# A transformer stack on one core: the passages between its sub-blocks rewritten by column halves, without a reciprocal, with shared chunks, four weight slots and no warm-up matmuls

## The chip, the core and the metric

The kernel runs on one core of a Trainium2 chip. TensorE (PE in the profile, with its weight loads as PEld), VectorE (DVE), ScalarE (ACT), GpSimd (POOL) and SyncE (SP) each work through their own list of instructions and meet at semaphores. The weights lie in HBM and come in by DMA that SP issues. The metric is the device time of one execution in microseconds, the median of the runs; less is better.

## The reference

A stack of eight sub-blocks on 272 tokens (16 meta tokens ahead of 256) with 1024 features. Each takes a norm of `h`, projects it up, works on the result, projects it back, norms that and adds it to `h`:

```python
for i in range(DEPTH):                                   # DEPTH = 2
    f1 = swiglu(rmsnorm(h, g[0]), w_gate[i, 0], w_up[i, 0], w_down[i, 0])
    h = h + FFN_RES * rmsnorm(f1, g[1])
    hn = rmsnorm(h, g[2])
    m = neighborhood_attention(hn, ...) if i % 2 == 0 else diff_attention(hn, ...)
    h = h + rmsnorm(m, g[3])
    f2 = swiglu(rmsnorm(h, g[4]), w_gate[i, 1], w_up[i, 1], w_down[i, 1])
    h = h + FFN_RES * rmsnorm(f2, g[5])
x = h[:, N_META:]                                        # then, on 256 tokens:
x = x + rms_norm(mixed(rms_norm(x, g_pre) @ w_in) @ w_out, g_post)
x = x + rms_norm(square(relu(rms_norm(x, g_mlp_pre) @ w_up)) @ w_down, g_mlp_post)
```

`swiglu(x) = (silu(x @ w_gate) * (x @ w_up)) @ w_down` with 2816 hidden features. All of it is in float32.

## The kernel before

**Layout.** `h` is kept feature-major: eight chunks of 128 features on the partitions, 272 (later 256) tokens along the free axis. The sub-blocks are numbered k = 0 to 7: FFN, NA (neighborhood attention), FFN, FFN, DA (differential attention), FFN, MIX (block-sparse attention beside an mLSTM), MLP. Sub-block k has two phases, 2k (up, or the projections of the mixer) and 2k + 1 (down, or out).

**Panels.** A weight matrix is walked through in panels of 256 columns by up to eight chunks of 128 rows. A chunk of a panel is two column halves of three matmuls each, since every float32 operand is split in a high and a low part: `x_hi*w_hi`, `x_lo*w_hi`, `x_hi*w_lo` (lines 554 to 556; `hid_hi` and `hid_lo` in place of `x` in the phase down, `mlp_hi` and `mlp_lo` in the MLP). So a full panel has 48 matmuls. An FFN has 22 panels up and 16 down (four groups of four panels, cut by `FFN_PARTS`, one group for each 256 output features), a mixer 12 and 4, the MLP 16 and 16.

**Weights.** SP loads a panel into one of four `raw` slots. ACT rounds it to `w_hi` (line 1030), DVE takes `w_lo = raw - w_hi` (line 1356), each into one of two slots. `split_ahead` does this two panels ahead: ACT waits until PE is done with the panel two before. The split of a panel comes ahead of the output work of the panel that PE has just finished.

**The passage from k to k + 1.** When the last panel of phase 2k + 1 is done, ACT squares the last two output chunks (`sq`, line 1048), DVE copies them (`y`, line 1457), PE adds the squares over the features with matmuls against ones (`sum_rest`, line 643; the first six chunks were added earlier by `sum_most`, line 628), ACT takes the root (`sd`, line 1064), DVE its reciprocal (`rstd`, line 1361). Then per chunk: `scaled = y * gain * rstd` on DVE (line 1386), `h += scaled` on POOL (line 1987), `x_hi` on ACT (line 1073), `x_lo` on DVE (line 1367), and the matmuls of that chunk in the first panel of phase 2k + 2. Between `sum_rest` and the first of these PE runs 18 matmuls that compute nothing used (`keep_warm`, line 637).

**The norm of the next sub-block** is not waited for by its matmuls: `x` is `h * gain` without the norm, and each output (`z`, line 1416) is multiplied by the reciprocal root afterwards. Its squares are taken by ACT and added by POOL (`sq_sum`, line 1980) under the first panel; `sum_most` runs in the middle of the second panel. The accumulators `acc` are two, used by turns; a panel starts when the panel two before it has been evacuated to `z`, so the third panel is the first that waits for that norm.

**The end.** After the MLP `h` is transposed by PE and copied to `out_rows`, and stored.

## Time and profile before

| | |
|---|---|
| median of 3 runs | 1570.98 us (1570.72 to 1574.1) |
| the profiled execution | 1585.2 us, its span 1583.4 us |
| PE busy | 1507.8 us, 95% of the span |
| DVE busy | 932.1 us, 59% |
| ACT busy | 663.6 us, 42% |
| POOL busy | 168.4 us, 11% |
| granted TensorE clock, mean | 0.972 |

A busy time is the sum over the instructions of an engine in the profiled execution. Shares are of the whole span; what a wait costs has to be read at its place. Where a row ends in brackets, the first number is how long the engine was idle before the instruction, and the name behind the arrow what released it. Where a row has a clock, 1.00 is TensorE at its full level of 2.4 GHz and about 0.5 its lower level of 1.2 GHz.

### The profile page before, as it was taken

The numbers are of one execution on the slowest core, as the hardware profiler recorded it, in microseconds if no ns is written. First come the engines' busy times: TensorE is split into PE (matmuls) and PEld (weight loads), VectorE is DVE, ScalarE is ACT, GpSimd is POOL, SyncE is SP. The second block draws the span as 40 slices with busy tenths as digits, with TensorE's granted clock in tenths as the row PEclk, the third lists the DMA queues.
The fourth block names the chain that finished last, engine by engine and source line by source line (L and its number), as shares of the span: only waits on it lengthen the run. The fifth ranks groups of instructions, "written<-read, shape, count | busy, mean of one in ns | idle before, by whom it ended". The sixth has DMA issues, their size and how long they took to land.

```text
span 1583.4 us, 27814 instructions
## 1 busy us (share of the span) xinstructions
PE 1507.8 (95%) x11580; PEld 1442.1 (91%) x11580; DVE 932.1 (59%) x1114; ACT 663.6 (42%) x827; POOL 168.4 (11%) x183
## 2 busy tenths in 40 slices
PE   6999999999899998999999999899998999999997
PEld 5999999978899998999989968899997987999996
DVE  5665455565765546665455474766546555677544
ACT  4343434444444434444333364444434433444332
POOL 1000029010300003000021000300003010210001
PEclk9999999999999999999999998999999987999998
DMA  7556864403355764554554402365564520355550
GB/s 224 163 184 175 223 195 148 146 29 107 114 179 181 182 195 137 166 179 146 164 170 159 161 1 81 107 187 189 158 196 141 179 81 1 107 162 189 182 186 27
DMA packets 250782, 233.55 MB, mean 147 GB/s; under 512 B 29759, under 2 KB 249844, under 8 KB 250688
## 3 DMA queue, kind: packets, MB, share of 16 engines
q1 hardware_dynamic: 250224, 231.96, 47.2%
q8 instruction: 70, 1.15, 0.3%
q10 hardware_dynamic: 464, 0.25, 0.1%
q14 instruction: 24, 0.20, 0.0%
HBM read 230.99 MB, written 1.12 MB: 147 GB/s over the span
## 4 chain that ended last, share of the span: by engine, by line
PE 84%; DVE 9%; ACT 3%; POOL 2%; issue 1%; DMA 1%; SPq 0%; POOLq 0%; DVEq 0%; ACTq 0%
PE acc L554 24%; PE acc L555 24%; PE acc L556 24%; DVE scaled L1386 3%; DVE rstd L1361 2%; PE aux L637 1%; POOL sq_sum L1980 1%; DVE x_lo L1367 1%; DVE w_lo L1356 1%; ACT w_hi L1030 1%; POOL h L1987 1%; PE acc L787 1%; PE acc L817 1%; PE aux L767 1%; PE aux L808 1%
## 5 line engine op out<-in xcount | busy, mean ns | idle before, releaser
L554 PE MATMUL acc<-x_hi,w_hi 128*128 128x272 f32 (+1 forms) x2432 | 704.2, 290 | 28.8 <-DVE x_lo L1367 19.7
L555 PE MATMUL acc<-x_lo,w_hi 128*128 128x272 f32 (+1 forms) x2432 | 699.7, 288 | 0.0
L556 PE MATMUL acc<-x_hi,w_lo 128*128 128x272 f32 (+1 forms) x2432 | 696.9, 287 | 0.0
L1356 DVE TENSOR_TENSOR w_lo<-raw,w_hi 128x2048 fp32r<-128x2048 f32 (+1 forms) x230 | 487.5, 2120 | 331.3 <-ACT w_hi L1030 331.3
L1030 ACT ACTIVATE w_hi<-raw 128x2048 fp32r<-128x2048 f32 (+1 forms) x230 | 406.0, 1765 | 409.3 <-PE acc L556 409.0
L554 PEld LDWEIGHTS acc<-x_hi,w_hi 128*128 128x128 f32 x2432 | 464.3, 191 | 37.9 <-issue 23.3
L555 PEld LDWEIGHTS acc<-x_lo,w_hi 128*128 128x128 f32 x2432 | 463.0, 190 | 0.4
L556 PEld LDWEIGHTS acc<-x_hi,w_lo 128*128 128x128 f32 x2432 | 463.0, 190 | 0.0
L554 PE MATMUL acc<-hid_hi,w_hi 128*128 128x272 f32 (+1 forms) x704 | 203.6, 289 | 0.3 <-DVE w_lo L1356 0.3
L555 PE MATMUL acc<-hid_lo,w_hi 128*128 128x272 f32 (+1 forms) x704 | 201.5, 286 | 0.0
L556 PE MATMUL acc<-hid_hi,w_lo 128*128 128x272 f32 (+1 forms) x704 | 200.9, 285 | 0.0
L1980 POOL TENSOR_TENSOR sq_sum<-sq_sum,sq 128x544 f32<-128x544 f32 (+1 forms) x40 | 63.7, 1593 | 1128.8 <-ACT sq L1048 1098.9
L554 PEld LDWEIGHTS acc<-hid_hi,w_hi 128*128 128x128 f32 x704 | 132.4, 188 | 1.6 <-DVE w_lo L1356 1.0
L555 PEld LDWEIGHTS acc<-hid_lo,w_hi 128*128 128x128 f32 x704 | 132.6, 188 | 0.1
L556 PEld LDWEIGHTS acc<-hid_hi,w_lo 128*128 128x128 f32 x704 | 132.6, 188 | 0.0
L1416 DVE TENSOR_TENSOR z<-acc,rstd 128x544 f32<-128x544 f32 (+1 forms) x112 | 79.0, 709 | 76.9 <-PE acc L556 76.7
L1331 ACT ACTIVATE hid_hi<-z 128x544 f32 (+3 forms) x44 | 28.7, 652 | 132.3 <-DVE z L1957 132.3
L554 PE MATMUL acc<-mlp_hi,w_hi 128*128 128x256 f32 x256 | 72.6, 284 | 0.0
L556 PE MATMUL acc<-mlp_hi,w_lo 128*128 128x256 f32 x256 | 72.4, 283 | 0.0
L555 PE MATMUL acc<-mlp_lo,w_hi 128*128 128x256 f32 x256 | 72.4, 283 | 0.0
L1987 POOL TENSOR_TENSOR h<-h,scaled 128x272 f32<-128x272 f32 (+1 forms) x60 | 55.2, 933 | 148.4 <-DVE scaled L1386 148.4
L637 PE MATMUL aux<-ones 128*128 128x128 f32 x424 | 60.4, 291 | 3.7 <-DVE neg_max L1560 2.6
(263 smaller groups left out, 1260.1 us busy)
## 6 DMA issues: line engine op xcount, KB each, us to landing
raw<-in_ffn_w_gate SPq DMA_DIRECT2D x44, 1024.0 KB, 5.3
raw<-in_ffn_w_up SPq DMA_DIRECT2D x44, 1024.0 KB, 5.3
raw<-in_ffn_w_down SPq DMA_DIRECT2D x32, 768.0 KB, 4.4
raw<-in_ffn_w_down SPq DMA_DIRECT2D x32, 640.0 KB, 4.3
raw<-in_w_up SPq DMA_DIRECT2D x16, 1024.0 KB, 5.4
raw<-in_w_down SPq DMA_DIRECT2D x16, 1024.0 KB, 5.1
raw<-in_na_w_qkv SPq DMA_DIRECT2D x12, 1024.0 KB, 5.1
raw<-in_da_w_qkv SPq DMA_DIRECT2D x12, 1024.0 KB, 5.1
```

The costliest lines, as they stand in the source:

```text
L554: nc.tensor.matmul(o, wh, xh, start=first, stop=False)
L555: nc.tensor.matmul(o, wh, xl, start=False, stop=False)
L556: return nc.tensor.matmul(o, wl, xh, start=False, stop=last)
L637: nc.tensor.matmul(bank[:, 0:P], ones[:, :], ones[:, :], start=True, stop=True)
L1030: nc.scalar.activation(w_hi[:, (ph.p0 + j) % 2, 0:nk * CW], raw[:, slot, 0:nk * CW], ACT.Copy)\
L1331: nc.scalar.activation(hid_hi[:, bass.ds(i * 4 + (j // 2) * 2, 2), 0:tokens], z[:, u, 1, :, 0:tokens], ACT.Copy).then_inc(hid_hi_ready, 1)
L1356: nc.vector.tensor_tensor(w_lo[:, part, 0:nk * CW], raw[:, slot, 0:nk * CW], w_hi[:, part, 0:nk * CW].bitcast(F32), ALU.subtract).then_inc ...
L1361: nc.vector.reciprocal(rstd[:, event % 2, 0:tokens], sd[:, 0:tokens]).then_inc(rstd_ready, 1)
L1386: nc.vector.scalar_tensor_tensor(out=scaled[:, c % 4, 0:tokens], in0=y[:, c, 0:tokens], scalar=gains[:, g1 + c:g1 + c + 1], in1=rstd[:, 1, ...
L1416: ins = nc.vector.tensor_tensor(dst, src, spread(0, tokens), ALU.mult)
L1980: nc.gpsimd.tensor_tensor(sq_sum[:, :, 0:tokens], sq_sum[:, :, 0:tokens], sq[:, pair % 2, :, 0:tokens], ALU.add).then_inc(sq_added, 1)
L1987: nc.gpsimd.tensor_tensor(h[:, c, 0:tokens], h[:, c, 0:tokens], scaled[:, c % 4, 0:tokens], ALU.add)\
```

## The change

**Column halves.** The last panel of each phase 2k + 1 runs through all its chunks for the first 128 columns and then for the second 128, so that the first of the last two output chunks is squared, scaled by its gain (`y`, line 1522 of the changed kernel) and done while PE computes the second.

**No reciprocal in the passage.** Instead of `h + y * gain / sd`, the passage forms `h * sd + y * gain`, that is `sd` times the new `h`. DVE does it alone (`scale_h`, then `add_y`), POOL's add goes. The next norm does not mind the factor, up to its epsilon, which is scaled too. For k > 0 `unscale_h` multiplies `h` back, as four DVE instructions of two chunks each, later in the sub-block, once the phase has the reciprocal; for k = 0 there is none. At the end the rows are scaled when they are copied out.

**Shared chunks.** The first two panels of phase 2k + 2 go through the chunks of `x` together, so that each chunk meets twelve matmuls. The third panel goes to other PSUM banks; the fourth waits for the evacuation. `sum_all`, the sum of the squares for the norm, is in the third panel after three of its chunks.

**Four slots.** `w_hi` has four slots, and `w_lo` is written in place over `raw`, which has four. So the first two panels of the next phase are split ahead of the passage, at the panel two before the last, and the loads wait for PE to be done with a panel (`panel_used`), no longer for the split.

**FFN_PARTS** cuts a down group into panels of 3, 3, 8 and 8 chunks in place of 6, 5, 6 and 5. `keep_warm` in the passage goes.

The core of the diff (of the removed code some lines only):

```diff
-FFN_PARTS = ((0, 6), (6, 5), (11, 6), (17, 5))
+FFN_PARTS = ((0, 3), (3, 3), (6, 8), (14, 8))
...
+        w_lo = sb("w_lo", [P, SLOTS, FULL * CW], F32R, [cursor[0]])
         raw = sb("raw", [P, SLOTS, FULL * CW])
-        w_hi = sb("w_hi", [P, 2, FULL * CW], F32R)
-        w_lo = sb("w_lo", [P, 2, FULL * CW], F32R)
+        w_hi = sb("w_hi", [P, SLOTS, FULL * CW], F32R)
...
-                wait(sp, w_lo_ready, p - 3)
+                wait(sp, panel_used, p - 3)
...
+            def last_panel(k_, free, chunks, only, rhs_hi, rhs_lo):
+                n = 2 * k_ + 1
+                p = PHASES[n].p0 + PHASES[n].panels - 1
+                tokens = rhs_hi.shape[2]
+                pe.wait_ge(w_lo_ready, p + 1)
+                if free is not None:
+                    pe.wait_ge(acc_free, free)
+                for m in range(2):
+                    for q, k in enumerate(chunks):
+                        if m == 1 and q == 4:
+                            sum_most(k_, tokens)
                         w = slice(q * CW + m * P, q * CW + m * P + P)
+                        mm = product(acc[:, 1, m, 0:tokens], w_hi[:, p % SLOTS, w], w_lo[:, p % SLOTS, w], rhs_hi[:, k, :],
+                                     rhs_lo[:, k, :], only and q == 0, q == len(chunks) - 1)
+                    mm.then_inc(panel_used if m else half_done, 1)
+                sum_rest(k_, tokens)
...
+            def first_panels(k_, tokens):
+                n = 2 * k_
                 ph = PHASES[n]
-                def one(i, j, halfway=None):
-                    def ready(k):
-                        pe.wait_ge(x_ready, 8 * split + k + 1)
-                    panel(n, i, j, i * 4 + (ph.a0 + j), j % 2, range(8), True, True,
-                          x_hi[:, :, 0:tokens], x_lo[:, :, 0:tokens], ready if j == 0 else lambda k: None,
-                          halfway)
-                for j in range(4):
-                    sums = j == (3 if sum_event % 2 else 1)
-                    one(0, j, (lambda: sum_most(sum_event, tokens)) if sums else None)
+                for k in range(DC):
+                    pe.wait_ge(x_ready, SPLIT_IN[k_] + k + 1)
+                    for j in range(2):
+                        if k == 0:
+                            pe.wait_ge(w_lo_ready, ph.p0 + j + 1)
+                            pe.wait_ge(acc_free, ph.a0 - 1 + j)
+                        mm = chunk(banks(n, 0, j)[:, :, 0:tokens], (ph.p0 + j) % SLOTS, k, x_hi[:, :, 0:tokens],
+                                   x_lo[:, :, 0:tokens], k, k == 0, k == DC - 1)
+                        if k == DC - 1:
+                            mm.then_inc(panel_used, 1)
...
+                    first_panels(k_, tokens)
+                    one(0, 2, ph.a0, sums, at=3)
+                    one(0, 3, ph.a0 + 2)
...
-                    keep_warm(aux[:, 0, :], 18)
...
+            def high(n, i, j, piece=0, pieces=1):
+                if isinstance(i, int):
+                    n, local = next_panel(n, i * 4 + j)
+                    i, j = divmod(local, 4)
                 ph = PHASES[n]
+                slot = (ph.p0 + j) % SLOTS
+                size = parts_of(n)[j % 4][1] * CW // pieces
+                w = slice(piece * size, piece * size + size)
+                if piece == 0:
+                    act.wait_ge(raw_full[slot], (i + ((ph.p0 + j) // 4 + 1)) * 16)
+                ins = nc.scalar.activation(w_hi[:, slot, w], raw[:, slot, w], ACT.Copy)
+                if piece == pieces - 1:
+                    ins.then_inc(w_hi_ready, 1)
...
+            def boundary(k):
+                tokens = SUBS[k][4]
+                square_half(k, 0)
+                square_half(k, 1)
+                deviation(k, tokens)
+                if k == MLP:
+                    return
+                n = 2 * k + 2
+                for c in range(DC):
+                    high_part(k + 1, c)
+                    if c % 2:
+                        high(n, 0, 2, c // 2, 4)
+                        square(n, c // 2, h[:, c - 1:c + 1, 0:tokens], tokens)
+                high(n, 0, 3)
+                deviation_in(k + 1, tokens)
...
-                    split_ahead(n, i, j)
+                    if local <= last - 2:
+                        high(n, i, j + 2)
+                    if local == last - 2 and k < MLP:
+                        high(n, i, j + 3)
+                        high(n, i, j + 4)
+                    if local == last:
+                        boundary(k)
...
+            def scale_h(k, c0, c1):
+                tokens = SUBS[k][4]
+                s = sd[:, 0:tokens].unsqueeze(1).broadcast_to([P, c1 - c0, tokens])
+                nc.vector.tensor_tensor(h[:, c0:c1, 0:tokens], h[:, c0:c1, 0:tokens], s, ALU.mult).then_inc(scaled_ready, c1 - c0)
+            def add_y(k, c0, c1):
+                tokens = SUBS[k][4]
+                dve.wait_ge(scaled_ready, DC * k + c1)
+                nc.vector.tensor_tensor(h[:, c0:c1, 0:tokens], h[:, c0:c1, 0:tokens], y[:, c0:c1, 0:tokens], ALU.add)\
+                    .then_inc(h_ready, c1 - c0)
...
             def residual(k):
-                _, g1, _, _, tokens = SUBS[k]
-                dve.wait_ge(acc_free, PHASES[2 * k + 1].a0 + 4)
-                reciprocal(2 * k + 1, tokens)
-                for c in range(DC + 3):
-                    if c < DC:
-                        if k < MLP:
-                            wait(dve, h_ready, DC * (k + 1) + c - 3 if c >= 4 else 0)
-                        elif c >= 4 and c % 2 == 0:
-                            dve.wait_ge(h_ready, DC * (k + 1) + c // 2 - 1)
-                        elif c >= 4:
-                            dve.wait_ge(h_last, (c - 3) // 2)
-                        nc.vector.scalar_tensor_tensor(
-                            out=scaled[:, c % 4, 0:tokens], in0=y[:, c, 0:tokens],
-                            scalar=gains[:, g1 + c:g1 + c + 1], in1=rstd[:, 1, 0:tokens],
-                            op0=ALU.mult, op1=ALU.mult).then_inc(scaled_ready, 1)
-                    if c >= 3 and k < MLP:
-                        low_part(k + 1, c - 3)
-                    if k == MLP and c < DC and c % 2:
-                        dve.wait_ge(scaled_ready, DC * k + c + 1)
-                        nc.vector.tensor_tensor(h[:, c, 0:tokens], h[:, c, 0:tokens], scaled[:, c % 4, 0:tokens],
-                                                ALU.add).then_inc(h_last, 1)
-                last = PHASES[2 * k + 1].panels - 1
-                split_ahead(2 * k + 1, last // 4, last % 4)
+                tokens = SUBS[k][4]
+                for m in range(2):
+                    dve.wait_ge(sq_ready, squares_before(2 * k + 1) + 4 + m)
+                    ins = scaled_y(k, 6 + m, acc[:, 1, m, 0:tokens], tokens)
+                ins.then_inc(acc_free, 1)
+                dve.wait_ge(sd_ready, 2 * k + 2)
+                scale_h(k, 0, 1)
+                add_y(k, 0, 1)
+                scale_h(k, 1, 2)
+                add_y(k, 1, 2)
+                for q in range(1, 4):
+                    scale_h(k, 2 * q, 2 * q + 2)
+                    if k < MLP:
+                        low_part(k + 1, 2 * q - 2)
+                    if k == MLP and q == 1:
+                        dve.wait_ge(sd_turned, 1)
+                        nc.vector.reciprocal(row_recip[:, 0:2], aux[:, 1, 0:2 * P:P]).then_inc(rows_ready, 1)
+                    if q == 3:
+                        dve.wait_ge(acc_free, PHASES[2 * k + 1].a0 + 4)
+                    add_y(k, 2 * q, 2 * q + 2)
+                    if k < MLP:
+                        low_part(k + 1, 2 * q - 1)
+                if k == MLP:
+                    return
+                low_part(k + 1, 6)
+                low_part(k + 1, 7)
+                low(2 * k + 2, 0, 2)
+                low(2 * k + 2, 0, 3)
...
+            def unscale_h(k, tokens):
+                for q in range(4):
+                    if q == 0:
+                        dve.wait_ge(x_ready, SPLIT_IN[k] + 8)
+                        dve.wait_ge(sq_ready, squares_before(2 * k) + 4)
+                    c = slice(2 * q, 2 * q + 2)
+                    nc.vector.tensor_tensor(h[:, c, 0:tokens], h[:, c, 0:tokens], spread(1, tokens), ALU.mult)\
+                        .then_inc(h_scaled, 1)
...
+                if k > 0:
+                    unscale_h(k, tokens)
...
-            def add_branch(k, tokens):
-                for c in range(0, DC, 2 if k == MLP else 1):
-                    pool.wait_ge(scaled_ready, DC * k + c + 1)
-                    nc.gpsimd.tensor_tensor(h[:, c, 0:tokens], h[:, c, 0:tokens], scaled[:, c % 4, 0:tokens], ALU.add)\
-                        .then_inc(h_ready, 1)
```

What DVE does in the passage from sub-block 0 to 1, before; `scaled` is line 1386, `x_lo` the low part of a chunk of the next input:

```order
L1457 COPY y<-acc 128x544
L1361 RECIPROCAL rstd<-sd 128x272
L1386 SCALAR_TENSOR_TENSOR scaled<-y,gains,rstd 128x272 x4
L1367 SCALAR_TENSOR_TENSOR x_lo<-h,gains,x_hi 128x272
L1386 SCALAR_TENSOR_TENSOR scaled<-y,gains,rstd 128x272
```

and the same place on DVE in the changed kernel, from the last two output chunks on:

```order
L1522 TENSOR_SCALAR y<-acc,gains 128x272 x2
L1528 TENSOR_TENSOR h<-h,sd 128x272
L1534 TENSOR_TENSOR h<-h,y 128x272
L1528 TENSOR_TENSOR h<-h,sd 128x272
L1534 TENSOR_TENSOR h<-h,y 128x272
L1528 TENSOR_TENSOR h<-h,sd 128x544
L1512 SCALAR_TENSOR_TENSOR x_lo<-h,gains,x_hi 128x272
L1534 TENSOR_TENSOR h<-h,y 128x544
L1512 SCALAR_TENSOR_TENSOR x_lo<-h,gains,x_hi 128x272
```

The reciprocal and three of the four `scaled` ahead of the first `x_lo` are gone; five passes over `h`, which POOL shared before, stand there now.

What DVE does where sub-block 2, an FFN, goes from its phase up to its phase down, before: `z` are the last two outputs up, `w_lo` the split of the down panels, `hid_lo` the low part of the last hidden chunks:

```order
L1416 TENSOR_TENSOR z<-acc,rstd 128x544
L1356 TENSOR_TENSOR w_lo<-raw,w_hi 128x1536
L1416 TENSOR_TENSOR z<-acc,rstd 128x544
L1356 TENSOR_TENSOR w_lo<-raw,w_hi 128x1280
L1957 TENSOR_TENSOR z<-z 128x544
L1960 TENSOR_TENSOR hid_lo<-z,hid_hi 128x544
L1356 TENSOR_TENSOR w_lo<-raw,w_hi 128x1536
L1356 TENSOR_TENSOR w_lo<-raw,w_hi 128x1280
L1356 TENSOR_TENSOR w_lo<-raw,w_hi 128x1536
L1457 COPY y<-acc 128x544
```

and in the changed kernel; line 1583 is `unscale_h`, line 1522 the outputs of the first down group:

```order
L1612 TENSOR_TENSOR z<-acc,rstd 128x544
L1501 TENSOR_TENSOR w_lo<-raw,w_hi 128x768
L1612 TENSOR_TENSOR z<-acc,rstd 128x544
L1501 TENSOR_TENSOR w_lo<-raw,w_hi 128x768
L2153 TENSOR_TENSOR z<-z 128x544
L2156 TENSOR_TENSOR hid_lo<-z,hid_hi 128x544
L1583 TENSOR_TENSOR h<-h,rstd 128x544 x4
L1501 TENSOR_TENSOR w_lo<-raw,w_hi 128x2048 x2
L1501 TENSOR_TENSOR w_lo<-raw,w_hi 128x768
L1522 TENSOR_SCALAR y<-acc,gains 128x272 x2
L1501 TENSOR_TENSOR w_lo<-raw,w_hi 128x768
L1501 TENSOR_TENSOR w_lo<-raw,w_hi 128x2048 x2
```

The splits of the first two down panels are half as large, and between `hid_lo` and the split of the third panel stand the four instructions of `unscale_h`.

## Rows read from the trace of the kernel before

**Rows 1.** The page: busy engines, and PE's matmuls on x with idle time before.

```profile
PE 1507.8 (95%) x11580; PEld 1442.1 (91%) x11580; DVE 932.1 (59%) x1114; ACT 663.6 (42%) x827; POOL 168.4 (11%) x183
...
L554 PE MATMUL acc<-x_hi,w_hi 128*128 128x272 f32 (+1 forms) x2432 | 704.2, 290 | 28.8 <-DVE x_lo L1367 19.7
```

**Rows 2.** Timeline (start, length) of the passage 0 to 1, all engines.

```profile
224.23 0.29 PE L556 MATMUL acc<-hid_hi,w_lo 128*128 128x272 f32 x1
224.55 0.62 ACT L1048 ACTIVATE sq<-acc 128x544 f32<-128x544 f32 x1 [2.70 <-PE acc L556]
225.23 1.19 PE L643 MATMUL aux<-sq,ones 128*128 128x272 f32 x4 [0.71 <-ACT sq L1048]
226.25 4.18 PE L637 MATMUL aux<-ones 128*128 128x128 f32 x36
226.45 0.49 ACT L1064 ACTIVATE sd<-aux,eps 128x272 f32<-128x272 f32 x1 [1.27 <-PE aux L643]
227.04 1.85 DVE L1361 RECIPROCAL rstd<-sd 128x272 f32<-128x272 f32 x1 [1.11 <-ACT sd L1064]
228.93 2.75 DVE L1386 SCALAR_TENSOR_TENSOR scaled<-y,gains,rstd 128x272 f32<-128x272 f32 x4
229.51 3.70 POOL L1987 TENSOR_TENSOR h<-h,scaled 128x272 f32<-128x272 f32 x4 [20.35 <-DVE scaled L1386]
231.60 0.99 DVE L1367 SCALAR_TENSOR_TENSOR x_lo<-h,gains,x_hi 128x272 fp32r<-128x272 f32 x1
232.74 0.44 PE L554 MATMUL acc<-x_hi,w_hi 128*128 128x272 f32 x1 [2.31 <-DVE x_lo L1367]
233.44 0.49 DVE L1367 SCALAR_TENSOR_TENSOR x_lo<-h,gains,x_hi 128x272 fp32r<-128x272 f32 x1
233.66 0.43 PE L555 MATMUL acc<-x_lo,w_hi 128*128 128x272 f32 x1
...
250.06 1.36 DVE L1416 TENSOR_TENSOR z<-acc,rstd 128x544 f32<-128x544 f32 x2
...
250.94 0.36 PE L554 MATMUL acc<-x_hi,w_hi 128*128 128x272 f32 x1 [0.56 <-DVE z L1416]
```

**Rows 3.** Windows of 3.5 us from a passage's first matmul: PE, PEld, DVE, ACT, POOL, PEclk.

```profile
232.70:236.20 3.50, 3.46 (x16) 3.49 (x17) 3.50 (x6) 1.47 (x4) 2.43 (x3) 0.52 0.02 5
398.00:401.50 3.50, 2.90 (x18) 2.40 (x18) 3.50 (x6) 1.47 (x4) 2.43 (x3) 1.00 0.00 0
...
1378.60:1382.10 3.50, 3.18 (x16) 3.00 (x17) 3.50 (x6) 1.62 (x4) 2.40 (x4) 0.66 0.00 0
```

**Rows 4.** Timeline of DVE and ACT, sub-block 2 from up to down.

```profile
524.51 0.72 DVE L1416 TENSOR_TENSOR z<-acc,rstd 128x544 f32<-128x544 f32 x1 [1.76 <-PE acc L556]
536.51 0.72 DVE L1416 TENSOR_TENSOR z<-acc,rstd 128x544 f32<-128x544 f32 x1 [2.58 <-PE acc L556]
...
540.11 0.66 ACT L1331 ACTIVATE hid_hi<-z 128x544 fp32r<-128x544 f32 x1 [2.26 <-DVE z L1957]
...
540.80 0.73 DVE L1960 TENSOR_TENSOR hid_lo<-z,hid_hi 128x544 fp32r<-128x544 f32 x1 [0.73 <-ACT hid_hi L1331]
```

**Rows 5.** Groups by line and form: count, busy, mean ns, idle before.

```profile
L1356 DVE TENSOR_TENSOR w_lo<-raw,w_hi 128x2048 fp32r<-128x2048 f32 x166 | 383.3, 2309 | 216.0 <-ACT w_hi L1030 216.0
...
L1807 DVE TENSOR_TENSOR x_lo<-aux,x_hi 128x272 fp32r<-128x272 f32 x8 | 3.2, 437 | 0.6 <-ACT x_hi L1276 0.3
...
L1030 ACT ACTIVATE w_hi<-raw 128x2048 fp32r<-128x2048 f32 x166 | 317.7, 1914 | 289.6 <-PE acc L556 289.5
...
L1980 POOL TENSOR_TENSOR sq_sum<-sq_sum,sq 128x544 f32<-128x544 f32 x23 | 37.3, 1620 | 585.6 <-ACT sq L1048 556.5 <-ACT sq L1051 27.7
```

**Rows 6.** DMA issues by line: count, KB each, us from issue to landing.

```profile
raw<-in_ffn_w_gate SPq DMA_DIRECT2D x44, 1024.0 KB, 5.3
```

**Rows 7.** Timeline of the end: the last matmul of the MLP, the last copy.

```profile
1567.74 0.28 PE L556 MATMUL acc<-mlp_hi,w_lo 128*128 128x256 f32 x1
...
1579.88 0.69 DVE L1970 COPY out_rows<-aux 128x512 f32<-128x512 f32 x1 [0.33 <-PE aux L1008]
```

More of the change, by code:

```diff
@@ L160, in program @@
         sd = sb("sd", [P, NT])
[L161 removed]
+        floor = sb("floor", [P, NT])
         gains = sb("gains", [P, G_COLS])
@@ L556, in product, with chunk, panel @@
                 return nc.tensor.matmul(o, wl, xh, start=False, stop=last)
-            def panel(n, i, j, a, pair, chunks, first, last, rhs_hi, rhs_lo, wait_rhs, halfway=None):
+            def chunk(o, slot, q, xh, xl, k, first, last):
+                for m in range(2):
+                    w = slice(q * CW + m * P, q * CW + m * P + P)
+                    mm = product(o[:, m, :], w_hi[:, slot, w], w_lo[:, slot, w], xh[:, k, :], xl[:, k, :], first, last)
+                return mm
+            def panel(n, i, j, free, o, chunks, first, last, rhs_hi, rhs_lo, wait_rhs, halfway=None, at=4):
@@ L560, in panel @@
                 p = i * 4 + (PHASES[n].p0 + j)
-                slot = (PHASES[n].p0 + j) % 2
                 pe.wait_ge(w_lo_ready, p + 1)
-                if first:
-                    wait(pe, acc_free, a - 1)
+                if free is not None:
+                    wait(pe, acc_free, free)
                 for q, k in enumerate(chunks):
-                    if q == 4 and halfway is not None:
+                    if q == at and halfway is not None:
                         halfway()
                     wait_rhs(k)
-                    for m in range(2):
-                        w = slice(q * CW + m * P, q * CW + m * P + P)
-                        mm = product(acc[:, pair, m, 0:rhs_hi.shape[2]], w_hi[:, slot, w], w_lo[:, slot, w],
-                                     rhs_hi[:, k, :], rhs_lo[:, k, :], first and q == 0,
-                                     last and q == len(chunks) - 1)
```

407 lines of the change are left out of this document (246 added, 161 removed).

## The prediction

> **What bounds the kernel now.** I read the page first: PE is busy 95% of the span, DVE 59%, ACT 42%, POOL 11%, and of PE's idle time ahead of its commonest matmul, 28.8 us, 19.7 were ended by `x_lo` [rows 1]. So PE bounds the kernel nearly everywhere, and only places where PE waits, or runs work that nothing uses, can give time. I then read the timeline of one passage, where both stand [rows 2], windows on the same place in the other passages for the clock [rows 3], and the timeline of DVE and ACT where an FFN goes from up to down, because the change writes that order anew [rows 4].
>
> Let E be the time at which PE could follow the last matmul of a phase down: 224.23 + 0.13 = 224.36 in the passage 0 to 1. The third panel up starts at 250.94, that is 26.6 us later [rows 2]. Two panels of 48 matmuls take 12.0 us when nothing is late, the distance of two evacuations `z` [rows 4], 0.125 us for each matmul. So a passage costs 14.6 us beyond its matmuls: 8.4 to the first one (square, sum, root, reciprocal 1.85, four `scaled`, the POOL add, `x_hi`, `x_lo`), the rest in waits for each chunk of x, in the sums and in the wait for `z`. The warm-ups fill 4.18 us of it that were waited out anyway [rows 2], so taking them away gives nothing by itself. There are seven passages.
>
> Windows of 3.5 us from each passage's first matmul show a granted clock of 0.52 to 0.68 in five of seven and 1.00 in two, though the warm-ups stand ahead of all; yet 16 to 18 matmuls run in each [rows 3]. At the lower level matmuls follow each other by 0.23 us (232.74 to 233.66 is four) [rows 2]; a chunk of six takes 1.4 us then, about what DVE needs to deliver the next. So today the lower clock costs nearly nothing.
>
> **The change, part by part.** The sums are made against the profiled 1585.2 us, which lies 14.2 us above the median of the runs, 1570.98; I carry the difference over to that median.
>
> *A passage to its first matmul.* The last square is of one column half: it starts 0.32 after the last matmul, as now, and takes about 0.5 in place of 0.62. The two matmuls of the sum are half of the four records of 1.19, and the root starts at E + 1.35, where it started at E + 2.09. DVE starts 0.59 behind the root's start, as now [rows 2], at E + 1.94. Then two passes for chunk 0 and two for chunk 1, each behind the other, 0.44 each, by a DVE operation on two inputs of the same size [rows 5]; one `scale_h` of two chunks, 0.72 less the overlap, by `z` of the same size [rows 4]; one `x_lo`, 0.49 [rows 2]. PE starts at E + 4.9, not 8.4.
>
> *From there to the fourth panel,* the first that waits for an evacuation now. A chunk of x meets twelve matmuls, 1.5 us at the full level, and DVE delivers one every 1.2 us (half of a `scale_h` and half of an `add_y` of two chunks, and one `x_lo`), so DVE no longer sets the pace. That also uncovers the clock: what runs at the lower level is now paid. Without warm-ups I take all seven passages to start there, for 3.4 us as in the windows [rows 3], which loses 3.4 x (1 - 0.125/0.23) = 1.5 us. Below, it is 0 (the full level is kept); above, 3.0 (a stretch twice as long). The sums in the third panel are 0.7. They come after three of its chunks, 2.25 us in; behind them stand 1.2 (sum and root), 0.45, 0.59, the reciprocal 1.85 and two `z`, 1.36 [rows 2], which with the semaphores is 8.0 us, while the panel with its sums has 6.7 in all: the fourth panel waits 1.25. Sum: 4.9 + 1.5 + 0.7 + 1.25 = 8.35 in place of 14.6, a gain of 6.2, for seven passages **43.4 us**. In the MLP three operations stand between the two evacuations, by those of the FFN 0.72 + 0.66 + 0.73 = 2.1 [rows 4]: **-2.1**.
>
> *The end.* From E = 1567.86 to the last copy's end at 1580.57 are 12.7 us [rows 7]. The reciprocal's 1.85 leaves the chain, the half square gives 0.7 to the root, and two passes of two chunks take little less than now: **+3.1**, my choice between 2 and 4.
>
> *FFN, up to down.* Here the new order costs. Let U be the last matmul up. Two down panels of three chunks last 2 x 18 x 0.125 = 4.5 us; they lasted 8.25 with six and five chunks. The third panel has eight chunks and wants its `w_lo`, 2.31 us [rows 5]. It stands on DVE behind the last `z` (starts at U + 0.19, 0.72), a `w_lo` of three chunks (0.9, between 0.72 for 544 and 2.31 for 2048 elements), the product 0.72, then ACT's `hid_hi` 0.66 and `hid_lo` 0.73, which end at U + 3.9 [rows 4, 5]; then, for sub-blocks 2, 3 and 5, four instructions of `unscale_h`, each a 544-element pass with two inputs, 0.65 apart: U + 6.5. Its end is at U + 8.8, and PE waits 4.3 us. In sub-block 0 nothing is unscaled, but ACT's `w_hi` (1.91 behind `hid_hi` [rows 5]) is there at U + 5.0: the end is at U + 7.3, a wait of 2.8. Together 2.8 + 3 x 4.25 = **-15.6**. Each such idle stretch may cost the clock as the passages do: I take 1.5 for three and half of that for the shorter one, **-5.25** (between 0 and 12, four times the 3.0).
>
> *FFN, group ends.* At each of three inner group ends of four FFNs, ACT squares (0.32 + 0.63), splits three chunks (0.85 by the same scaling) and eight (1.91), and DVE needs 2.31 for the latter's `w_lo`: together, less the overlaps, 5.75 us, against 4.5 of matmuls in the two short panels: 1.25 each, twelve times, **-15.0**. The bound below is 0, if ACT runs ahead of what I read; above 2 each, if the two `y` and the short `w_lo` on DVE come first.
>
> *Mixers.* A raw panel lands 5.3 us behind its issue [rows 6], so ACT holds for the next phase's second panel ahead of the third output's square: 0.4 at three mixers, **-1.2**. The half-size last panels, the `y` with gain and the missing POOL adds lie under PE's work and cost nothing; that cover is 6.0 us for each panel against about 4 us of DVE work.
>
> Sum: 43.4 - 2.1 + 3.1 = 44.4 won, 15.6 + 5.25 + 15.0 + 1.2 = 37.05 lost. The net gain is 7.3 us: 1585.2 becomes 1577.9, and the median 1570.98 becomes **1564**.
>
> A rule of the Trainium skill speaks against leaving out the warm-ups and against the new waits: "TensorE: Matmul & The Clock Gate", section "Why this matters for your kernels", says to avoid idle gaps on PE between bursts of matmuls, since it goes back to half rate after one. The trace agrees in part: five of seven passages fall to the lower level even with warm-ups in the gap [rows 3]. By that rule the clock costs the 1.5 us of a stretch at all eleven places and not at some, which is 16.5 in place of my 10.5 + 5.25 = 15.75: nearly the same sum.
>
> **The rivals.**
>
> *A, the forecast:* passages shorter by 6 us each, most of it given back at the FFNs; 1553 to 1572. Chance 0.45.
>
> *B, the FFN waits do not come.* If ACT and DVE reach the third panel's split in time, the 15.6 + 5.25 + 15.0 = 36 us are not lost: 1528. Against it: `w_lo` of eight chunks stands behind `hid_lo` and `unscale_h` in DVE's order, and an engine works in order. Chance 0.10.
>
> *C, the clock takes back the passages (slower).* If each of the eleven stretches at the lower level lasts longer than the 3.4 us of the windows, the forecast falls: every further 2.2 us of such a stretch costs 1 us at eleven places. From 1.5 to 3.0 us each it is 16.5 more, 1580. It decides, against no change, from 4.9 us for each stretch (7.3/11 = 0.66 us more). For it: half the passages' matmuls stand at a clock well below 1 with warm-ups; without, PE idles 4 us but for the sums. Against it: today's stretches end after 3.4 us by themselves. Chance 0.25.
>
> *D, DVE beside POOL (no change).* The first `x_lo` took 0.99 us with POOL adding beside it, the same form 0.49 at 233.44 [rows 2]. POOL keeps three adds of squares, 1.62 each [rows 5], in the passage; if they hold up DVE's passes over `h`, `x_lo` and `w_lo` of the third panel by 1 us in each passage, 7 us go, and it is 1571. Against it: the adds come after the first chunks, when DVE is ahead. Chance 0.20. The Trainium skill, "SBUF — State Buffer", section "Who interferes with whom", has the mechanism: a DVE operation with two SBUF inputs and a GpSimd one share a port pair that one of them holds for a whole instruction. The two `x_lo` agree with it.
>
> **How the numbers follow.** About 0.2%, 3.1 us, is what a measurement of this kernel can tell from no change. A (0.45) is mostly faster, B (0.10) faster, C (0.25) slower in most of it, D (0.20) about the same with a tail on both sides: faster 0.53, same 0.20, slower 0.27. For the range, 0.1 is left out below, which is B, and 0.1 above, the upper part of C: from 1547, where the group ends cost nothing (1564 - 15 and 2 for their clock), to 1580. A alone reaches from 1553 to 1572.
>
> **What would show it.** In the profile after: PE's first matmul at E + 4.9 and the fourth panel 8.35 us beyond its three panels; a wait of PE for `w_lo` of 2.8 to 4.3 us where each FFN goes down, behind two short panels; twelve waits of about 1.2 at group ends; windows at half clock behind each. It is wrong if the FFN waits are missing or twice as long, if matmuls stay at the lower level for over 5 us after a passage, or if `x_lo` still paces PE there.

## The result and the profile after

The changed kernel takes 1585.88 us in the median (1582.44 to 1590.49, 4 runs) beside 1572.24 us for the kernel before (1570.72 to 1574.1, 4 runs): a ratio of 1.0079, 95% interval 1.0044 to 1.0113. It is slower, by 13.6 us, where 1564 was forecast, in a range from 1547 to 1580. The execution whose trace is read here took 1590.49 us.

The page after, its first line and PE's two commonest matmuls that wait (columns as in [rows 1]):

```profile
PE 1480.3 (93%) x11314; PEld 1417.1 (89%) x11314; DVE 966.9 (61%) x1189; ACT 657.1 (41%) x856; POOL 122.3 (8%) x131
...
L581 PE MATMUL acc<-x_hi,w_hi 128*128 128x272 f32 (+1 forms) x2320 | 674.5, 291 | 41.2 <-DVE x_lo L1512 24.2
...
L581 PE MATMUL acc<-hid_hi,w_hi 128*128 128x272 f32 (+1 forms) x704 | 208.2, 296 | 25.7 <-DVE w_lo L1501 25.5
```

and the last of these before:

```profile
L554 PE MATMUL acc<-hid_hi,w_hi 128*128 128x272 f32 (+1 forms) x704 | 203.6, 289 | 0.3 <-DVE w_lo L1356 0.3
```

PE is busy 27 us less than in [rows 1], chiefly since the warm-ups are gone, and idle more. Its matmuls on `hid` now wait 25.7 us in all, where they waited 0.3; that is the new place, the phases down.

The same passage as [rows 2], after (all engines, start and length):

```profile
233.73 0.28 PE L583 MATMUL acc<-hid_hi,w_lo 128*128 128x272 f32 x1
...
235.26 0.49 ACT L1155 ACTIVATE sd<-aux,eps 128x272 f32<-128x272 f32 x1 [0.82 <-PE aux L727]
...
235.78 0.44 DVE L1528 TENSOR_TENSOR h<-h,sd 128x272 f32<-128x272 f32 x1 [0.80 <-ACT sd L1155]
...
238.08 0.50 DVE L1512 SCALAR_TENSOR_TENSOR x_lo<-h,gains,x_hi 128x272 fp32r<-128x272 f32 x1
...
238.63 0.59 PE L581 MATMUL acc<-x_hi,w_hi 128*128 128x272 f32 x1 [3.41 <-DVE x_lo L1512]
...
241.33 3.75 POOL L2177 TENSOR_TENSOR sq_sum<-sq_sum,sq 128x544 f32<-128x544 f32 x2 [23.63 <-ACT sq L1126]
...
242.28 1.60 DVE L1512 SCALAR_TENSOR_TENSOR x_lo<-h,gains,x_hi 128x272 fp32r<-128x272 f32 x1
...
261.10 0.36 PE L581 MATMUL acc<-x_hi,w_hi 128*128 128x272 f32 x1 [0.68 <-DVE z L1612]
```

With E = 233.73 + 0.13 = 233.86, the first matmul is at E + 4.8 (4.9 forecast) and the fourth panel waits 0.68 (1.25 forecast). It starts 9.2 us beyond its three panels of 6.0 (8.35 forecast). What the clock did behind that first matmul stands in windows of 3 us from it (columns as in [rows 3]):

```profile
238.63:241.63 3.00, 3.00 (x13) 3.00 (x14) 3.00 (x6) 2.81 (x6) 0.30 (x1) 0.50 0.01 2
241.63:244.63 3.00, 3.00 (x16) 3.00 (x15) 3.00 (x4) 1.72 (x4) 2.86 (x2) 0.55 0.00 0
244.63:247.63 3.00, 3.00 (x26) 3.00 (x25) 2.80 (x5) 1.93 (x5) 0.46 (x1) 1.00 0.02 5
```

13 and 16 matmuls where the third window has 26: by the clock of these windows the lower level of 1.2 GHz lasts 5.7 us (3.0 of the first, 2.7 of the second), not the 3.4 of the forecast. So it is, within 0.3 us, in five of the seven passages; in the other two it lasts 3.1 and 3.4. By the forecast's own formula, 5.7 x (1 - 0.125/0.23), it costs 2.6 us where 1.5 was taken.

Sub-block 2 going down, on DVE and PE (beside [rows 4]):

```profile
546.30 0.72 DVE L1612 TENSOR_TENSOR z<-acc,rstd 128x544 f32<-128x544 f32 x1 [4.41 <-PE acc L583]
...
549.90 2.62 DVE L1583 TENSOR_TENSOR h<-h,rstd 128x544 f32<-128x544 f32 x4
552.44 5.36 DVE L1501 TENSOR_TENSOR w_lo<-raw,w_hi 128x2048 fp32r<-128x2048 f32 x3
...
554.78 0.48 PE L581 MATMUL acc<-hid_hi,w_hi 128*128 128x272 f32 x1 [4.01 <-DVE w_lo L1501]
...
571.09 0.39 PE L581 MATMUL acc<-hid_hi,w_hi 128*128 128x272 f32 x1 [0.28 <-DVE w_lo L1501]
574.14 0.39 PE L581 MATMUL acc<-hid_hi,w_hi 128*128 128x272 f32 x1 [0.53 <-DVE w_lo L1501]
```

PE waits 4.01 us for the third panel's split, as forecast (4.25), and 0.28 and 0.53 at the first group end. The four waits for the third panel are 2.71, 4.01, 4.01 and 3.98.

And one thing that was not forecast at all, in sub-block 1, on DVE, POOL and PE:

```profile
247.19 5.67 DVE L1501 TENSOR_TENSOR w_lo<-raw,w_hi 128x2048 fp32r<-128x2048 f32 x2
...
263.96 13.01 DVE L1501 TENSOR_TENSOR w_lo<-raw,w_hi 128x2048 fp32r<-128x2048 f32 x1 [1.92 <-ACT w_hi L1112]
...
251.57 23.25 POOL L2193 TENSOR_TENSOR na_bias<-na_bias,na_mask 128x256 f32<-128x256 f32 x32
...
277.03 0.60 PE L581 MATMUL acc<-x_hi,w_hi 128*128 128x272 f32 x1 [9.69 <-DVE w_lo L1501]
```

A split that takes 2.31 us elsewhere [rows 5] takes 13.01. It ends at 276.97, which is 2.15 after POOL's 32 adds of a mask end at 274.82: DVE got its turn only then. PE waits 9.69 us. In the kernel before, the same adds and the first whole split beside them were:

```profile
246.96 33.76 POOL L1999 TENSOR_TENSOR na_bias<-na_bias,na_mask 128x256 f32<-128x256 f32 x32
...
253.67 2.90 DVE L1356 TENSOR_TENSOR w_lo<-raw,w_hi 128x2048 fp32r<-128x2048 f32 x1 [2.25 <-ACT w_hi L1030]
```

There the adds took longer, 33.76 us in place of 23.25, and the splits beside them 2.35 to 2.90.

To see where the rest went, the span is cut at the last matmul of each phase. The kernel before is taken from a second profile of it (run e1_before_again below, span 1572.5, close to its median; the changed kernel's span is 1588.7). Times in us:

```text
stage                                         before   after   change   forecast
FFN 0 down                                      67.1    76.6     +9.5      +7.3
passage, up of NA                               89.3    96.1     +6.8      -6.2
attention and out of NA, passage, up of FFN 2  221.2   216.1     -5.1      -5.8
FFN 2 down                                      67.1    76.9     +9.9      +9.5
passage, up of FFN 3                           146.7   141.3     -5.4      -6.2
FFN 3 down                                      67.1    77.0     +9.9      +9.5
passage, up of DA                               89.3    84.1     -5.2      -6.2
attention and out of DA, passage, up of FFN 5  223.4   221.0     -2.4      -5.8
FFN 5 down                                      65.2    73.9     +8.6      +9.5
passage, up of MIX                              86.4    81.3     -5.2      -6.2
mixer and out of MIX, passage, up of MLP       183.4   183.3     -0.1      -3.7
MLP down                                        93.0    91.3     -1.7       0
end                                             15.7    12.7     -3.0      -3.1
```

With the first phase (-0.4) the changes add up to +16.2, the forecasts to -7.4. The largest miss is the stage up of NA, 13.0 us.

### The profile page after: what moved, and what is told of

Its sections match the earlier page's. It is cut to its first block, busy times and chain, and to the rows that moved or that the text cites. A ratio compares the mean times of both kernels' runs of the same rounds, so it can differ in the third digit from the quotient of the medians.

```text
span 1588.7 us, 26924 instructions
## 1 busy us (share of the span) xinstructions
PE 1480.3 (93%) x11314; PEld 1417.1 (89%) x11314; DVE 966.9 (61%) x1189; ACT 657.1 (41%) x856; POOL 122.3 (8%) x131
## 4 chain that ended last, share of the span: by engine, by line
PE 83%; DVE 9%; ACT 4%; DMA 2%; issue 2%; POOL 1%; SPq 0%; DVEq 0%; ACTq 0%
PE acc L581 24%; PE acc L582 23%; PE acc L583 23%; DVE w_lo L1501 3%; ACT w_hi L1112 2%; PE aux L734 1%; DVE rstd L1506 1%; PE acc L876 1%; DVE h L1528 1%; PE acc L906 1%; DMA raw<-in_ffn_w_up 1%; PE aux L856 1%; PE aux L897 1%; DVE z L1612 1%; DMA raw<-in_na_w_qkv 1%
## 5 line engine op out<-in xcount | busy, mean ns | idle before, releaser
L581 PE MATMUL acc<-x_hi,w_hi 128*128 128x272 f32 (+1 forms) x2320 | 674.5, 291 | 41.2 <-DVE x_lo L1512 24.2
L582 PE MATMUL acc<-x_lo,w_hi 128*128 128x272 f32 (+1 forms) x2320 | 673.5, 290 | 0.0
L583 PE MATMUL acc<-x_hi,w_lo 128*128 128x272 f32 (+1 forms) x2320 | 671.2, 289 | 0.0
L1501 DVE TENSOR_TENSOR w_lo<-raw,w_hi 128x2048 fp32r<-128x2048 f32 (+1 forms) x230 | 503.3, 2196 | 68.4 <-ACT w_hi L1112 67.8
L581 PEld LDWEIGHTS acc<-x_hi,w_hi 128*128 128x128 f32 x2320 | 449.6, 194 | 46.4 <-DVE x_lo L1512 26.4
L1112 ACT ACTIVATE w_hi<-raw 128x2048 fp32r<-128x2048 f32 (+2 forms) x251 | 405.4, 1626 | 109.8 <-DMA raw<-in_ffn_w_down 30.5
L582 PEld LDWEIGHTS acc<-x_lo,w_hi 128*128 128x128 f32 x2320 | 448.3, 193 | 0.2
L583 PEld LDWEIGHTS acc<-x_hi,w_lo 128*128 128x128 f32 x2320 | 447.9, 193 | 0.0
L581 PE MATMUL acc<-hid_hi,w_hi 128*128 128x272 f32 (+1 forms) x704 | 208.2, 296 | 25.7 <-DVE w_lo L1501 25.5
L1522 DVE TENSOR_SCALAR y<-acc,gains 128x256 f32<-128x256 f32 (+1 forms) x56 | 25.4, 487 | 163.5 <-ACT sq L1126 80.9
L2156 DVE TENSOR_TENSOR hid_lo<-z,hid_hi 128x544 f32 (+3 forms) x44 | 31.6, 717 | 39.0 <-ACT hid_hi L1476 39.0
```

The costliest lines, as they stand in the source:

```text
L581: nc.tensor.matmul(o, wh, xh, start=first, stop=False)
L582: nc.tensor.matmul(o, wh, xl, start=False, stop=False)
L583: return nc.tensor.matmul(o, wl, xh, start=False, stop=last)
L1112: ins = nc.scalar.activation(w_hi[:, slot, w], raw[:, slot, w], ACT.Copy)
L1501: nc.vector.tensor_tensor(w_lo[:, slot, w], raw[:, slot, w], w_hi[:, slot, w].bitcast(F32), ALU.subtract)\
L1522: return nc.vector.tensor_scalar(y[:, c, 0:tokens], src, gains[:, g1:g1 + 1], None, ALU.mult)
```

## The experiments

Ten kernels ran; the ratios are to the kernel before, where the changed kernel has 1.0079.

**e1_before_again: the kernel before, unchanged.** No edit.

> The kernel before, unchanged, profiled once more. Theory: the 14 us by which its first profile (1585.2) lay above its median (about 1572) came from TensorE's clock in the stage MIX, 0.59 to 0.83 there, which has nothing to do with the change; then a second profile shows another clock in that stage and lies elsewhere, between 1570 and 1586, and differs from the first in MIX alone, by up to 10 us. Rival: profiling costs this kernel 14 us each time; then it is 1585 again with the same clock of 0.6 to 0.8 in MIX.

It took 1574.28 us, its span 1572.5. The windows over the stage of MIX, from the last matmul of its phase up to the last of the MLP's, before (first profile) and here:

```profile
1281.43:1474.74 193.31, 184.10 (x1268) 167.91 (x1267) 126.93 (x197) 72.50 (x106) 20.59 (x21) 0.89 0.34 109
```

```profile
1280.38:1463.79 183.41, 173.49 (x1269) 159.71 (x1268) 126.17 (x197) 72.64 (x106) 20.61 (x21) 0.94 0.36 115
```

The same work, 9.9 us shorter at a higher clock, as the theory has it, and the profiled time is not 1585 again, so the rival fell; every other stage but one (NA's rest, 1.4) agrees within 0.5 us. So the first profile of before held some 10 us that the median does not have, and a forecast built as a difference was carried to the median rightly; but comparing only the two profiles would have shown +5.3 us where the medians differ by 13.6.

**e2_bias_paced: the mask adds with pauses.**

```diff
 for hd in range(16):
+    if hd % 2 == 0:
+        pool.wait_ge(panel_used, PHASES[2 * NA].p0 + 3 + hd // 2)
     for t in range(2):
         b = na_bias[...]
```

> The changed kernel, but GpSimd's 32 adds of the mask to the neighborhood bias wait, four at a time, for one further panel of sub-block 1 each, in place of running back to back. Theory: the split on VectorE that took 13.01 us in place of 2.3 was held up by these adds, which ran for 23.25 us without a pause, 0.73 each; with pauses it takes at most some 5 us, PE's wait of 9.7 us at panel 5 of sub-block 1 is gone, and the time falls by 9 to 12 us to about 1574 to 1577. Rival: the split was late for its raw panel or for its place in the slot; then the wait stays and the time stays within 3 us of the changed kernel.

1580.61 us, 1.0033 (1.0007 to 1.0059). DVE and POOL there:

```profile
268.00 2.28 DVE L1501 TENSOR_TENSOR w_lo<-raw,w_hi 128x2048 fp32r<-128x2048 f32 x1
```

```profile
260.46 2.83 POOL L2195 TENSOR_TENSOR na_bias<-na_bias,na_mask 128x256 f32<-128x256 f32 x4 [8.56 <-PE aux L583]
267.33 4.94 POOL L2195 TENSOR_TENSOR na_bias<-na_bias,na_mask 128x256 f32<-128x256 f32 x4 [4.04 <-PE acc L583]
```

The split takes 2.28 us, and now four adds take 4.94 (2.83 for the four before them, with no split beside). The stage from passage to the end of NA's phase up falls from 96.1 to 83.6 us, 12.5 less, and PE's wait is gone. The adds were the cause. The time falls by less than the 9 to 12 us that were expected: by the ratios it is 7 (1.0079 less 1.0033), with intervals of 4 to 5 us to either side, and in the trace other stages give some 3 us back.

**e7_bias_onewait, e9_bias_wait2, e10_bias_reversed: the same adds in one batch.** One wait ahead of the batch, for the first three panels (e7) or the first two (e9) of sub-block 1; or no wait and the heads in opposite order (e10):

```diff
+pool.wait_ge(panel_used, PHASES[2 * NA].p0 + 3)       # e7; + 2 in e9
-for hd in range(16):
+for hd in reversed(range(16)):                         # e10 alone
```

> The changed kernel, with GpSimd's 32 mask adds held back as one batch until panel 3 of sub-block 1 is done, and then run back to back. Theory: what starves VectorE is an unbroken stream of GpSimd's adds that is already running when a split arrives; the stream starts with the evacuation of that panel and the split stands right behind it, so the split is held until the stream ends, some 20 us, and PE waits 15 us or more. Rival: a split that stands right behind the evacuation gets its turn between two adds, as in the paced kernel (2.28 us), and takes the stream apart as in the kernel before (splits of 2.3 to 2.9, the adds 34 us in all): then there is no wait of PE there, and the time is 7 to 12 us under the changed kernel.

> The changed kernel, GpSimd's 32 mask adds as one batch that waits once, for the first two panels of sub-block 1. The batch then starts about 1 us later than in the changed kernel, with VectorE's two splits already over, and the split of the fifth panel arrives some 10 us into it. Theory: a split is held to the end of a batch when it arrives late in an unbroken stream (12.4 us into it in the changed kernel, against 6.7 in the kernel before and 3.4 where the batch waited for panel 3): here it is held again, for over 10 us, and PE waits about 10 us. Rival: what held it was that the batch began while a split was running, or what VectorE did at its start; then the split takes 2.3 to 3 us and the wait is gone, with a time 7 to 12 us under the changed kernel.

> The changed kernel, with GpSimd's 32 mask adds in the opposite order of heads, nothing else. Theory: the place of the adds' data in memory has no part in it; the split is held to the end of the batch again (13 us in all) and PE waits 9.7 us. Rival: which rows of the bias are added while the split arrives decides; then the split takes 2.3 to 3 us and the wait is gone.

One time each: 1577.96, 1594.7 and 1588.67 us. The batch and the first split beside it, in e7, then e9, then e10:

```profile
258.71 34.62 POOL L2194 TENSOR_TENSOR na_bias<-na_bias,na_mask 128x256 f32<-128x256 f32 x32 [8.58 <-PE aux L583]
...
262.10 2.29 DVE L1501 TENSOR_TENSOR w_lo<-raw,w_hi 128x2048 fp32r<-128x2048 f32 x1 [1.91 <-ACT w_hi L1112]
```

```profile
251.14 22.13 POOL L2194 TENSOR_TENSOR na_bias<-na_bias,na_mask 128x256 f32<-128x256 f32 x32 [1.04 <-PE acc L583]
...
261.47 13.96 DVE L1501 TENSOR_TENSOR w_lo<-raw,w_hi 128x2048 fp32r<-128x2048 f32 x1 [1.91 <-ACT w_hi L1112]
```

```profile
251.34 23.22 POOL L2193 TENSOR_TENSOR na_bias<-na_bias,na_mask 128x256 f32<-128x256 f32 x32
...
263.70 13.00 DVE L1501 TENSOR_TENSOR w_lo<-raw,w_hi 128x2048 fp32r<-128x2048 f32 x1 [1.91 <-ACT w_hi L1112]
```

In e7 the theory fell: the batch was as unbroken as before, yet a split that came 3.4 us into it took its turn at once, and so did all later ones, the batch stretching to 34.6 us, as it did to 33.8 in the kernel before. PE's wait is gone and the stage takes 83.6 us, as in e2: a later start of the batch was enough, the pauses of e2 were not needed. In e9 and e10 a split that came 10.3 and 12.4 us into it was held to its end, and PE waited 10.6 and 9.7 us. So it was in the three runs below that leave the batch as changed (e3, e4 and e8): the split came 10.2 to 12.1 us into it and took 13.3 to 15.2. The order of heads plays no part. Nor is it the batch's start under a running split by itself: in e9 too it began 0.2 us ahead of that split's end, but so did the batch of the kernel before, at 246.96, under a split from 245.80 to 248.26, and there the next one, 6.7 us into the batch, took 2.90. So what goes with the hold, in six runs of six, is that the adds had run for 10 us or more beside no split; where a split came within 7 us of their start, it was not held. Whether it is that time, or what else DVE did meanwhile (two reciprocals in the changed kernel, one in the kernel before, none in e7), stays open.

**e3_parts: the old cut of the down groups.**

```diff
-FFN_PARTS = ((0, 3), (3, 3), (6, 8), (14, 8))
+FFN_PARTS = ((0, 6), (6, 5), (11, 6), (17, 5))
```

> The changed kernel with the down groups cut into 6, 5, 6 and 5 chunks as before, all else as changed. Theory: the short first panels are what makes PE wait for the third one's split; the four waits of 2.7 to 4.0 us, the twelve of 0.5 to 0.8 at the group ends and the lower clock behind the long ones go, each phase down falls from 76.6 to about 67 us, and the time falls by 34 to 38 us to about 1549. The last column half has 5 chunks in place of 8 to hide the first half's square, which may cost up to 0.5 in each of four passages. Rival: the unscaling of h (2.6 us on VectorE) makes the split late whatever the cut; then about 3 x 2 us of waits stay, and the gain is under 30.

1549.36 us, 0.9842 (0.9805 to 0.9878): 36.5 us less than the changed kernel, in the middle of the theory's range. The phases down are 67.5, 67.6, 67.5 and 64.6 us long, 37.1 less in all, and of the waits for the third panel one, in sub-block 5, is left:

```profile
1124.92 0.39 PE L581 MATMUL acc<-hid_hi,w_hi 128*128 128x256 f32 x1 [0.45 <-DVE w_lo L1501]
```

So the rival fell: with the old cut the unscaling hardly makes this split late. Five chunks hide the first half's square as well as eight did: the wait ahead of the last sum is 0.49 in both.

**e8_unscale_later: unscaling behind the third panel's split.** In sub-blocks 2, 3 and 5:

```diff
+if local == 0 and k in (2, 3, 5):      # behind low(n, i, j + 2)
+    unscale_h(k, tokens)
...
-if k > 0:                              # at the old place
+if k in (NA, DA, MIX, MLP):
     unscale_h(k, tokens)
```

> The changed kernel with the four instructions of the unscaling of h put behind the split of the third down panel in sub-blocks 2, 3 and 5 (ahead of it as changed). Theory: they are 2.6 us of what makes this split late, the rest is the chain z, product, hid_hi, w_hi, split, as in sub-block 0, where PE waits 2.7 us without any unscaling; the three waits fall from 4.0 to about 2.7 and the time by 4 us, to about 1582. Rival: the unscaling only fills VectorE's wait for w_hi; then the waits stay at 4.0.

1578.88 us, 1.0031 (1.0008 to 1.0055). The wait in sub-block 2 on PE:

```profile
556.33 0.40 PE L581 MATMUL acc<-hid_hi,w_hi 128*128 128x272 f32 x1 [2.64 <-DVE w_lo L1501]
```

The waits are 2.64, 2.64 and 2.77, as in sub-block 0; the three phases fall by 1.3, 1.4 and 2.7 us, 5.4 together (in the third the clock, too, stays at 1.00 behind the wait). By the ratios the time falls by 7.5, more than the 4 expected, with intervals of 4 to 5 us to either side. So of a wait of some 4 us, 1.3 are the unscaling, and 2.7 the chain behind the last `z`.

**e4_warm: 14 warm-ups in each passage of the changed kernel.**

```diff
+if k < MLP:
+    keep_warm(aux[:, 0, :], 14)
```

> The changed kernel with 14 warm-up matmuls in each of the seven passages, in the 3.4 us in which PE waits for the first chunk. Theory: after an idle gap PE runs 5 to 6 us at the lower level, 13 matmuls in 3 us in place of 26, which costs 2.7 us a passage; with warm-ups it runs at the full level at least in part of the passages, as two of seven did before, and 4 to 14 us come back: about 1572 to 1582. But at the full level chunks of x are wanted every 1.5 us, and VectorE, held up by GpSimd's adds of squares for 2.5 us in each passage, becomes what PE waits for, so that less than 2.7 comes back of each. Rival: the clock falls for the idle time before, in the square and sum; then the stretches stay and the time is within 3 us.

1578.65 us, 1.0024 (0.9998 to 1.0049), 8.6 us less by the ratios. The first window of 3 us of the passage 0 to 1, and the fourth panel's wait:

```profile
237.77:240.77 3.00, 3.00 (x24) 3.00 (x25) 3.00 (x6) 2.82 (x6) 0.29 (x1) 1.00 0.02 6
```

```profile
258.02 0.36 PE L581 MATMUL acc<-x_hi,w_hi 128*128 128x272 f32 x1 [1.03 <-DVE z L1614]
```

1.00 in all seven passages, 24 matmuls where 13 ran; so the rival fell. The stages of a passage with the up phase of FFN 3, DA and MIX fall by 2.1, 2.3 and 1.9 us. In six passages PE now waits 1.0 to 1.4 us for the fourth panel (0.7 without), so a part goes into that, but none into waits for x beyond 0.3 for the first chunk.

**e5_before_nowarm: the kernel before without its warm-ups.**

```diff
-if k < 7:
-    keep_warm(aux[:, 0, :], 18)
```

> The kernel before with nothing changed but the 18 warm-up matmuls of each passage taken away. Theory: in the kernel before, the first panel of a passage is paced by the delivery of chunks (one in 1.34 us), so that the lower clock behind an idle gap of some 6.5 us costs it little: at 0.50 in all seven, a chunk of six matmuls takes 1.4 us and not 1.34; the second panel is at the full level again or nearly. The time rises by 0 to 10 us, likeliest 4. Rival: the warm-ups are worth as much here as in the changed kernel, where 14 of them in each passage brought all seven to 1.00 and each phase up 2 us: then it rises by 14 or more.

1572.21 us, 0.9998 (0.9981 to 1.0014): no change. The first window of the passage 0 to 1 (beside the first line of [rows 3]):

```profile
232.90:236.40 3.50, 3.50 (x15) 3.50 (x16) 3.50 (x6) 1.47 (x4) 2.40 (x3) 0.50 0.00 0
```

All seven windows read 0.50 to 0.59, and it costs nothing: 15 matmuls in place of 16. There the delivery of chunks sets the pace, and the clock is covered. Nor is the reason that the warm-ups never helped the clock: in e1, with them, the same passage ran at 1.00,

```profile
233.14:236.64 3.50, 2.92 (x18) 2.37 (x18) 3.50 (x6) 1.48 (x4) 2.40 (x3) 1.00 0.02 5
```

and its stage, passage and up of NA, took 89.3 us there, at 0.52 in the first profile of before, and at 0.50 here.

**e6_combined: the edits of e2, e3 and e4 in the changed kernel.**

> The changed kernel with the three single edits together: down groups of 6, 5, 6 and 5 chunks, GpSimd's mask adds paced by panels, 14 warm-ups in each passage. Theory: the three costs lie at different places (phases down, sub-block 1, passages) and add: by the traces of the single edits 37 + 12 + 14 = 63 us less in the sums over stages, by their medians 36.5 + 5 + 7 = 49 less; so 1523 to 1537, 0.968 to 0.977 of the kernel before. Rival: they share a cost (with the wait of sub-block 1 gone the passages or VectorE take it back), and the sum is under 42 us: over 1544.

1530.21 us, 0.971 (0.9684 to 0.9736): by the ratios 46 us under the kernel before and 58 under the changed one. Its page:

```profile
PE 1473.6 (96%) x11510; PEld 1417.1 (93%) x11510; DVE 954.7 (62%) x1189; ACT 658.0 (43%) x856; POOL 138.7 (9%) x131
...
L581 PE MATMUL acc<-x_hi,w_hi 128*128 128x272 f32 (+1 forms) x2320 | 664.8, 287 | 12.9 <-DVE z L1614 8.1
```

PE's idle time ahead of its matmuls on x falls from 41.2 to 12.9 us. By the ratios the single edits give 7, 37 and 9 us, 53 together, beside 58 here: within the intervals the three costs add, and this version beats both kernels.

## Why the prediction was wrong, step by step

**To the first matmul** was right: E + 4.6 to 5.0 for 4.9 over the seven passages. The reciprocal and all four `scaled` that stood ahead of the first `x_lo` are gone from the chain.

**From there to the fourth panel** was right in mechanism and off in one term. "For 3.4 us as in the windows, which loses 1.5 us": the stretch lasted 5.6 to 6.0 us in five passages and cost 2.6. The windows of before had warm-ups ahead of them; the row to read was what the clock does with none, and no row of before showed it. This is rival C in part, and its condition (over 4.9 us each) was met in these five; behind the waits of the FFNs the clock is 0.76 over the next 7 us, a stretch of 3.4. The fourth panel's wait came out 0.6 smaller; in the MLP it is 2.82, 2.1 more than elsewhere, as forecast. A passage gained 5.2 to 5.4 us in place of 6.2 (the stages with FFN 3, DA and MIX going up), and e4 gave 2 back. The prediction's sentence that taking the warm-ups away "gives nothing by itself" holds for the kernel before (e5); it does not carry over, because the change itself takes away the cover that made the clock free.

**FFN, up to down, and group ends** were right: 37.9 us for the four phases, 35.8 forecast with the clock, and e3 takes 36.5 back. Within it, the waits at the group ends are smaller than forecast (0.28 + 0.53 in the rows above, 0.7 to 1.1 at the twelve, for 1.25) and the rest is larger; e8 confirms the part of the unscaling (1.3 us of a wait, for 1.45).

**The end** was right, 3.0 for 3.1.

**Mixers** had the mechanism and a size that was far too small: "0.4 at three mixers". In DA's phase out (ACT, DVE, POOL and PE):

```profile
1004.93 1.92 ACT L1112 ACTIVATE w_hi<-raw 128x2048 fp32r<-128x2048 f32 x1 [1.82 <-DMA raw<-in_ffn_w_up]
1006.76 0.57 ACT L1126 ACTIVATE sq<-acc 128x512 f32<-128x512 f32 x1
...
1006.89 2.29 DVE L1501 TENSOR_TENSOR w_lo<-raw,w_hi 128x2048 fp32r<-128x2048 f32 x1 [1.06 <-ACT w_hi L1112]
...
1007.41 2.89 POOL L2177 TENSOR_TENSOR sq_sum<-sq_sum,sq 128x512 f32<-128x512 f32 x1 [6.53 <-ACT sq L1126]
1010.38 0.72 POOL L2181 TENSOR_TENSOR sq_sum<-sq_sum 128x256 f32<-128x256 f32 x1
...
1011.15 0.70 PE L721 MATMUL aux<-sq_sum,ones 128*128 128x256 f32 x2 [2.43 <-POOL sq_sum L2181]
```

ACT's split of the next panel waits for its raw panel and the square stands behind it, and two adds on POOL follow, the first of them beside a split on DVE: 2.89 us where the one before it took 1.30. PE waited 1.15, 2.43 and 2.06 us for them at the three mixers, and the stages of DA and MIX miss their forecast by 3.4 and 3.6 us, in which the lower clock behind these waits (0.65 and 0.57 over the 4 us from the sum on) and in the passages has a part. This is read from the trace, and no run tested it. In the seven runs that leave these two stages as changed they took 219.7 to 223.0 and 177.8 to 188.6 us, so misses of this size are not clear of what the stages vary by.

**The step that failed** is the account of POOL. Rival D named DVE beside POOL and looked for it in the passage, with three adds of 1.62 us. There it came as told: an `x_lo` of 1.60 in place of 0.50 (shown above), and it cost nothing: PE was at the lower level and asked for a chunk only every 2.7 us, and in e4, at the full level with an `x_lo` of 1.61, it did not wait for one either. The cost came from the 32 mask adds in NA, which the forecast did not list among the work that DVE shares a time with; in its terms, "that cover is 6.0 us for each panel against about 4 us of DVE work" counted DVE's own work alone, and there one split took 13.01. It is 13.0 us between forecast and measurement at one stage, and 12.5 back in e2. The change itself made the room for it: the third and fourth panels are split in the passage, so that DVE has no split from 252.86 to 263.96, where it had none from 248.26 to 253.67 before, and the adds ran unbroken in that time. The trace of before has these adds with splits beside them that were hardly slowed (2.90 in the row above), so even a list of them would have priced the hold at little.

Together: -7.4 forecast, 13.0 from NA, 7.7 from the rest of the three mixers' stages, 2.8 from the three plain passages, 2.1 from the FFNs, less 2.0 from the MLP, the first phase and rounding, is the +16.2 of the traces. Why the MLP's phase down is 1.7 us shorter was not looked into.

## What to carry to other kernels

Before calling warm-ups useless, ask what paces the matmuls behind them: if it is a delivery, the lower clock is covered and they cost and give nothing; once a change removes that pace, the clock is paid in full. When an order is rewritten, list for every engine that shares something with the moved one all its batches in the same sub-block, not just those in the stretch that was moved. And a short first panel is only as good as the split of the panel behind it is early: count the chain that stands ahead of that split, on its engine, against the matmuls that cover it.
